# Value products in two halves and ahead of the transposes, row-wise weight splits and tile-wise stage entry in a hybrid attention and expert block

### What does this kernel compute?

```python
# FoX, per head and block of 128 queries
s = q @ k.T * scale + F[q] - F[k]          # causal, meta keys included
p = softmax(s)
o_a = p @ v
# SWA: window of 128, ALiBi slopes, one sink logit per head
o_b = softmax(concat(s_window, sink))[..., :-1] @ v
mix = sigmoid(ga) * (o_a @ w_fox_out) + sigmoid(gb) * (o_b @ w_swa_out)
hres = hres + mix @ w_out
h2 = rmsnorm(hres)
hres = hres + top4_of_32_expert_ffn(h2)    # clamped SwiGLU, biases
```

### What does the change do?

Four things are done in the attention and the stage behind it.

1. FoX value products: key blocks with an even number add into partitions 0 to 63 of bank 7, those with an odd number into partitions 64 to 127. After a group of four units ScalarE copies the half that is not the head's own to `token_major`, and VectorE's store adds the head's own half to it.
2. TensorE's order in a unit: scores of unit u+2, value products of unit u-1, transposes of unit u. The wait for `V` stands before the first value product instead of before the first scores.
3. The weight splits in FoX are done in rows of 128x512, four for each engine and weight, in units (3, 5, 6, 7) and (9, 11, 13, 15) of every 16.
4. At the entry of the output stage `T_hi` and `T_lo` are cut by token tile (first the four FoX columns of all tiles, then the four SWA columns), and TensorE waits per tile. The first four output units of VectorE are interleaved with the SWA cuts, and `take("mix")` and one split change place.

```diff
+        def split_hi_row(act, n, k):
...
+            ins = act.activation(whi[n % RING][:, k, 0:w], raw[n % RING][:, k, 0:w], ACT.Copy)
...
+        pv_count = [0]
+        for _, blocks in att_jobs:
+            pv_count.append(pv_count[-1] + min(2, len(blocks)))
+
+        HI_UNITS, LO_UNITS = (3, 5, 6, 7), (9, 11, 13, 15)
...
+                    def other_half(u):
+                        h, i = att[u]
+                        tiles = groups[0] if i in groups[0] else groups[1]
+                        rows, other = (EVEN, ODD) if h % 2 == 0 else (ODD, EVEN)
+                        act.wait_ge(s_pv, pv_count[jobs_of[u][-1] + 1])
...
+                            ins = act.activation(token_major[rows, h // 2, tiles[at] * P:(tiles[at] + n) * P],
+                                                 bank(7)[other, at * P:(at + n) * P], ACT.Copy)
+                            at += n
+                        ins.then_inc(s_half, 1)
...
-                        if u % 8 == 2 and u // 8 < RING:
-                            split_hi(act, N_PROJ + u // 8)
...
+                        if u % 16 in HI_UNITS:
+                            split_hi_row(act, N_PROJ + u // 16, HI_UNITS.index(u % 16))
+                        if u % GROUP == 0 and u:
+                            other_half(u - 1)
...
-                        dve.wait_ge(s_pv, jobs_of[u][-1] + 1)
+                        dve.wait_ge(s_half, u // GROUP + 1)
...
-                            ins = dve.tensor_copy(token_major[rows, h // 2, tiles[at] * P:(tiles[at] + n) * P],
-                                                  bank(7)[rows, at * P:(at + n) * P])
+                            dst = token_major[rows, h // 2, tiles[at] * P:(tiles[at] + n) * P]
+                            ins = dve.tensor_tensor(dst, dst, bank(7)[rows, at * P:(at + n) * P], ALU.add)
...
-                        if u % 8 == 2 and u // 8 < RING:
-                            split_lo(dve, N_PROJ + u // 8)
...
+                        if u % 16 in LO_UNITS:
+                            split_lo_row(dve, N_PROJ + u // 16, LO_UNITS.index(u % 16))
...
+                        if j == 0:
+                            pe.wait_ge(s_kv, 16 * 2)
                         job_done(pe, j)
-                        rows = slice(HD * (h % 2), HD * (h % 2) + HD)
+                        n_keys = len(key_blocks(h, i))
...
-                            ins = pe.matmul(bank(7)[rows, at * P:(at + 1) * P], V[0:n, tile, h * HD:(h + 1) * HD],
-                                            probsT[j % PT_RING][0:n, m, :], start=(b == 0),
-                                            stop=(b == len(key_blocks(h, i)) - 1))
-                        ins.then_inc(s_pv, 1)
+                            ins = pe.matmul(bank(7)[ODD if b % 2 else EVEN, at * P:(at + 1) * P],
+                                            V[0:n, tile, h * HD:(h + 1) * HD], probsT[j % PT_RING][0:n, m, :],
+                                            start=(b < 2), stop=(b >= n_keys - 2))
+                            if m >= len(blocks) - 2:
+                                ins.then_inc(s_pv, 1)
...
-                    pe.wait_ge(s_kv, 16 * 2)
                     scores(0)
                     scores(1)
...
+                        for j in jobs_of[u - 1] if u else []:
+                            value_products(j)
                         pe.wait_ge(s_norm, u + 1)
                         for j in jobs_of[u]:
                             turn(u, j)
-                        for j in jobs_of[u - 1] if u else []:
-                            value_products(j)
...
-                    for k in range(KT):
-                        act.activation(T_hi[:, k, :], token_major[:, k, :], ACT.Copy).then_inc(s_T_act, 1)
+                    for ks in (FOX_K, SWA_K):
+                        for t in range(TT):
+                            act.activation(T_hi[:, ks, tile_cols(t)], token_major[:, ks, tile_cols(t)],
+                                           ACT.Copy).then_inc(s_T_act, 1)
...
-                    for k in range(KT):
-                        dve.wait_ge(s_T_act, k + 1)
-                        dve.tensor_tensor(T_lo[:, k, :], token_major[:, k, :], T_hi[:, k, :].bitcast(f32),
-                                          ALU.subtract).then_inc(s_T_dve, 1)
+                    for t in range(TT):
+                        cut(0, t)
+                    for u in range(4):
+                        unit(u)
+                        for t in (2 * u, 2 * u + 1):
+                            cut(1, t)
...
-                            pe.wait_ge(s_T_dve, KT if kind == "swa" else FW // P)
+                        if u < 2 * TT:
+                            pe.wait_ge(s_T_dve, u + 1)
```

More of the change, by code:

```diff
@@ L217, in split_lo, with split_lo_row @@
                               whi[n % RING][:, :, 0:w].bitcast(f32), ALU.subtract).then_inc(s_lo, 1)
+        def split_hi_row(act, n, k):
+            if k == 0:
+                act.wait_ge(s_raw[n % RING], raw_done[n])
+                act.wait_ge(s_used, n - RING + 1)
+            w = sub_width(n)
+            ins = act.activation(whi[n % RING][:, k, 0:w], raw[n % RING][:, k, 0:w], ACT.Copy)
+            if k == HK - 1:
+                ins.then_inc(s_hi, 1)
+        def split_lo_row(dve, n, k):
+            if k == 0:
+                dve.wait_ge(s_hi, n + 1)
+            w = sub_width(n)
+            ins = dve.tensor_tensor(wlo[n % RING][:, k, 0:w], raw[n % RING][:, k, 0:w],
+                                    whi[n % RING][:, k, 0:w].bitcast(f32), ALU.subtract)
+            if k == HK - 1:
+                ins.then_inc(s_lo, 1)
         SUBS = 12
@@ L729, in block_kernel @@
         s_den = sem("s_den")
+        s_half = sem("s_half")
         s_O = sem("s_O")
@@ L791, in wide_ring @@
                 return (N_JOBS + 2 * w + a) % PT_RING
+            EVEN, ODD = slice(0, HD), slice(HD, 2 * HD)
             def job_done(eng, j):
@@ L854, in wide_store @@
                                        ACT.Copy).then_inc(w_O, 1)
+                    def other_half(u):
[3 more added lines that the diff above has]
+                        act.wait_ge(s_pv, pv_count[jobs_of[u][-1] + 1])
+                        at = 0
+                        while at < GROUP:
+                            n = 1
+                            while at + n < GROUP and tiles[at + n] == tiles[at] + n:
+                                n += 1
+                            ins = act.activation(token_major[rows, h // 2, tiles[at] * P:(tiles[at] + n) * P],
+                                                 bank(7)[other, at * P:(at + n) * P], ACT.Copy)
+                            at += n
+                        ins.then_inc(s_half, 1)
                     exponential(0)
                     for u in range(N_UNITS):
-                        if u % 8 == 2 and u // 8 < RING:
-                            split_hi(act, N_PROJ + u // 8)
                         if u + 1 < N_UNITS:
@@ L867, in _ @@
                             if j >= PT_RING:
-                                act.wait_ge(s_pv, j - PT_RING + 1)
+                                act.wait_ge(s_pv, pv_count[j - PT_RING + 1])
                             act.activation(probsT[j % PT_RING][:, 0:n, :],
@@ L880, in _ @@
                             else:
-                                act.wait_ge(s_pv, N_JOBS + old + 1)
+                                act.wait_ge(s_pv, pv_count[N_JOBS + old + 1])
                             act.activation(probsT[wide_ring(w, a)][:, :, :],
                                            bank(5 + a).rearrange("p (b q) -> p b q", b=4), ACT.Copy).then_inc(w_pt_act, 1)
+                        if w == 0:
+                            other_half(N_UNITS - 1)
                         if w >= 2:
@@ L1197, in job @@
                 return 2 * turns.index((kind, t))
+            FOX_K, SWA_K = slice(0, FW // P), slice(FW // P, KT)
+            N_CUT = 2 * TT
             with nc.Block() as block:
@@ L1292, in take @@
                             j = job(kind, t) + g
-                            dve.wait_ge(s_T_act, KT + j + 1)
+                            dve.wait_ge(s_T_act, N_CUT + j + 1)
                             dve.tensor_tensor(T_lo[:, g * 4:g * 4 + 4, tile_cols(t)],
@@ L1304, in unit @@
                         if kind == "fox":
-                            if half == 0 and t == 0:
-                                dve.wait_ge(s_T_dve, KT)
+                            if half == 0:
+                                dve.wait_ge(s_T_dve, TT if t < FW // P else N_CUT)
                             dve.tensor_tensor(dst, mix_bank(u), side[u % SIDE][:, :], ALU.mult).then_inc(s_o3, 1)
@@ L1364, in slots_of_tile, with cut @@
                                 step(dve.tensor_tensor(ex[:, t, :], ex[:, t, :], tok_gate[:, :, t, c], ALU.subtract))
-                    for k in range(KT):
-                        dve.wait_ge(s_T_act, k + 1)
```

(23 more changed lines are left out.)

### Where does the old version spend its time?

How to read it: one execution, slowest core, us unless ns; L and a number is a source line. 1 busy time by engine, 2 the same in 40 slices (tenths; PEclk the granted TensorE clock), 3 DMA queues, 4 the chain that set the end, 5 groups by cost and what they waited for, 6 DMA issues and landing times.

```text
span 2612.4 us, 44326 instructions
## 1 busy us (share of the span) xinstructions
PE 2437.6 (93%) x15950; PEld 1892.0 (72%) x15951; DVE 1696.0 (65%) x2249; ACT 1266.4 (48%) x1545; POOL 284.7 (11%) x181
## 2 busy tenths in 40 slices
PE   5999999799996979699999999999999999999997
PEld 4877787566665758567777777777777777777775
DVE  5341400045578445768787787789979997788776
ACT  4232311134457023446565565576656665556555
POOL 1000000000000100012112012111102111121211
PEclk9899999879999999799999999999999999999998
DMA  6122211400001423369698797699969997788768
GB/s 203 50 71 88 89 63 49 162 27 18 18 25 62 144 76 118 129 212 357 226 330 294 245 324 270 229 372 369 345 226 380 359 321 242 273 309 315 265 229 284
DMA packets 236709, 533.35 MB, mean 204 GB/s; under 512 B 15259, under 2 KB 33979, under 8 KB 236507
## 3 DMA queue, kind: packets, MB, share of 16 engines
q1 hardware_dynamic: 195472, 455.83, 48.1%
q0 software_dynamic: 18352, 57.95, 8.7%
q10 hardware_dynamic: 22811, 18.58, 2.2%
HBM read 486.74 MB, written 45.57 MB: 204 GB/s over the span
## 4 chain that ended last, share of the span: by engine, by line
PE 35%; DVE 11%; issue 7%; ACT 2%; DMA 2%; DVEq 1%; ACTq 0%; POOL 0%; SPq 0%; POOLq 0%
PE psum L258 8%; PE psum L259 8%; PE psum L260 8%; PE psum L2032 5%; DVE wlo L1895 4%; DVE mlo L1895 2%; PE psum L1986 2%; DMA raw<-w_up_dram 2%; ACT mhi L1742 1%; PE psum L2009 1%; PE psum L2016 1%; DVE up_part L1910 1%; DVE gate_part L1901 1%; DVE gate_part L1906 1%; DVEq L1599 1%
## 5 line engine op out<-in xcount | busy, mean ns | idle before, releaser
L1895 DVE TENSOR_TENSOR wlo<-raw,whi 128x2048 fp32r<-128x2048 f32 x256 | 585.0, 2285 | 116.7 <-ACT whi L1742 114.7
L1742 ACT ACTIVATE whi<-raw 128x2048 fp32r<-128x2048 f32 x256 | 487.4, 1911 | 192.4 <-DMA raw<-w_up_dram 152.0
L1895 DVE TENSOR_TENSOR mlo<-mraw,mhi 128x2048 fp32r<-128x2048 f32 x128 | 292.5, 2285 | 62.0 <-ACT mhi L1742 62.0
L258 PE MATMUL psum<-whi,xT_hi 128*128 128x512 f32 x768 | 311.7, 406 | 0.0
L259 PE MATMUL psum<-wlo,xT_hi 128*128 128x512 f32 x768 | 305.6, 398 | 0.0
L260 PE MATMUL psum<-whi,xT_lo 128*128 128x512 f32 x768 | 305.4, 398 | 0.0
L1742 ACT ACTIVATE mhi<-mraw 128x2048 fp32r<-128x2048 f32 x128 | 241.5, 1913 | 22.4 <-DMA mraw<-w_down_dram 20.7
L258 PE MATMUL psum<-whi,hT_hi 128*128 128x512 f32 (+3 forms) x600 | 235.8, 393 | 1.2 <-PE psum L260 1.2
L259 PE MATMUL psum<-wlo,hT_hi 128*128 128x512 f32 (+3 forms) x600 | 233.7, 389 | 0.0
L260 PE MATMUL psum<-whi,hT_lo 128*128 128x512 f32 (+3 forms) x600 | 231.6, 386 | 0.0
L258 PEld LDWEIGHTS psum<-whi,xT_hi 128*128 128x128 f32 x768 | 145.7, 190 | 38.6 <-issue 8.3
(11 more groups left out here) (280 smaller groups left out, 4720.0 us busy)
## 6 DMA issues: line engine op xcount, KB each, us to landing
raw<-w_up_dram SPq DMA_DIRECT2D x196, 1024.0 KB, 7.4
mraw<-w_up_dram SPq DMA_DIRECT2D x66, 1024.0 KB, 8.4
raw<-w_down_dram SPq DMA_DIRECT2D x64, 1024.0 KB, 7.7
mraw<-w_down_dram SPq DMA_DIRECT2D x64, 1024.0 KB, 6.5
raw<-w_in_dram SPq DMA_DIRECT2D x16, 1024.0 KB, 6.1
gate_d<-stage ACTq DMA_DIRECT2D x32, 256.0 KB
side<-gate_d POOLq DMA_DIRECT2D x32, 256.0 KB, 3.0
xin<-x_dram POOLq DMA_DIRECT2D x8, 512.0 KB, 4.3
```

The lines of the kernel that those rows point to most:

```text
L258: pe.matmul(dst, x_hi, w_hi, start=first, stop=False)
L1742: act.activation(mhi[m % MRING][:, :, :], mraw[m % MRING][:, :, :], ACT.Copy).then_inc(m_hi, 1)
L1895: dve.tensor_tensor(mlo[m % MRING][:, :, :], mraw[m % MRING][:, :, :], mhi[m % MRING][:, :, :].bitcast(f32), ALU.subtract).then_inc(m_lo, 1)
```

### How fast was the old version?

| | |
|---|---|
| median of 3 runs | 2613.96 us (2605.72 to 2624.93) |
| profiled execution, its own time | 2614.18 us |
| span of its profile | 2612.4 us, mean granted clock 0.964 |
| busy over the span | PE 93%, DVE 65%, ACT 48%, POOL 11% |
| 510 to 540 us | PE 27.67 us busy, granted clock 0.52 |
| 600 to 660 us | PE 56.29, DVE 35.44, ACT 26.66 us busy, clock 0.94 |
| 660 to 720 us (FoX) | PE 59.37, DVE 33.77, ACT 26.52 us busy, clock 1.00 |
| 800 to 810 us (SWA) | PE 7.52, DVE 9.64, ACT 7.72 us busy, clock 1.00 |
| PE's waits in 520 to 760 us | transposes for the normalise 4.6 us in 3 waits, for probsT copies 1.8 us in 7 |

### What was predicted before the run?

The prediction took TensorE to bound the FoX stage and summed 42 (50 less 8 for waits) + 6 + 3 + 4 = 55 us saved, giving 2559 us, range 2540 to 2592.

### Did it help?

The edit cost 2.5% of the run time.

| | before | after |
|---|---|---|
| median | 2611.23 us (2605.72 to 2624.93, 4 runs) | 2680.01 us (2673.05 to 2681.49, 4 runs) |
| ratio | | 1.025, 95% interval 1.0205 to 1.0295: slower |
| profiled execution, its own time | 2614.18 us | 2678.64 us |
| span, mean granted clock | 2612.4 us, 0.964 | 2676.9 us, 0.916 |

The account below looks back on a forecast made before the run.

Parts of the forecast that it names:

- TensorE bounds FoX: FoX stage, 660 to 720 us: TensorE is busy 59.4 us, VectorE 33.8 and ScalarE 26.5, so TensorE sets the pace.
- 8 us for new waits: FoX: 8 us taken back for new waits, as TensorE nears VectorE, and for the halves' extra copies; net 42 us.
- Halves save 71 ns a product, 50 us: FoX value products: alternating halves overlap as in SWA (139 ns against 68 each); 704 x 71 ns = 50 us saved.
- The new order gives VectorE and ScalarE time: FoX units: products ahead of transposes give VectorE's normalise and ScalarE's exponential time to finish; no separate size given.
- The wait for V, 6 us: Before FoX's first scores: the 16.0 us wait moves later, since first units need only kT and qT; 6 us gained.
- Row-wise splits, 3 us: FoX weight splits: rows instead of 2 us blocks remove most of the transposes' 4.6 us normalise wait; 3 us gained.
- The stage entry, 4 us: Output stage entry: tile-wise cuts instead of four whole columns let TensorE start some 4 us earlier.
- The strongest way to the other side: FoX: halves don't overlap, or products wait about 1 us for probsT, 64 units losing 64 us; total 2625 us.

### Why was the prediction wrong?

**The main cause.** TensorE's clock stood at 0.50 (1.2 GHz) through FoX but for 7 us, the last 293 us of it without a break, so FoX took 341.1 us instead of 247.0. That +94 us is more than the 30 us that everything else gave. It takes two parts of the change together, the value products in two halves (instead of all those of a unit in the one half of its head) and their place ahead of the transposes: with both the kernel took 2680.0 us, with the halves and the old order 2575.7, with one half, a plain copy and the new order 2559.0, and with one half and the old order 2568.3.

The halves need a store in two steps (ScalarE's copy, then VectorE's add). With the products moved ahead, TensorE waits for it some 1.2 us at the start of a group of four units (with the transposes first the longest such wait was 0.4 us), and in or just behind such waits the clock fell. With the stores and their wait left out, and TensorE's instructions the same, FoX took 193.0 us at a clock of 1.00 from 516 us on. The wait alone isn't enough: with one half, the new order and the same two-step store, TensorE had 14 waits of 1.00 to 1.23 us, the clock fell at one of them and was back in 3.4 us, and the kernel took 2579.7 us. In halves, a fallen clock stayed down: for 293 us in the changed kernel, for 212 us with the wait for V put back, and for the 155 us to the end of FoX where the halves began with the third head.

Why the products in halves keep it down isn't shown. At 0.50 TensorE waited for the store only 0.88 us in 44, and with the old order the clock stayed at 0.50 until 584 us with no wait from 510 to 570, so waits aren't the likely reason. Nor do halves always hold it: the first rise in FoX came at 516, 518 and 523 us in three runs with halves and the new order, but at 546 us in the changed kernel, without a wait for the store before it. Some 15 us of the gap between 341.1 and 193.0 us (half of those 30 us, an estimate) thus can't be laid to the wait.

**TensorE bounds FoX: right.** The prediction had TensorE set the pace of FoX. Its busy time fills nearly all of that stage in every run. But busy time isn't speed: the busy share of the stretch from 553 us on was 98% at half the clock. The prediction counted instructions at the full clock and held that clock fixed (the terms of 50 us saved and 8 us for new waits both rest on it), though the profile before had shown stretches at 0.52, 0.78 and 0.93 in the same stage. This is the step that failed: the clock was at 0.50 in 334 of the 341 us.

**Halves save 71 ns a product, 50 us: too high.** The prediction took the pace of SWA's products over to FoX. At full clock a value product went from 141 ns (50.92 us for 362, with one half and the two-step store) to 101 ns (45.10 us for 445, in halves without stores), not to the 68 ns of SWA. That is 40 x 704 = 28 us; FoX at full clock was 26 us shorter with halves and no stores than with one half (193.0 to 219.0). The Trainium skill, "TensorEngine Tiling (Array Packing)", section "Theoretical Speedup", gives up to 2x for a dimension of 64 or less; this kernel's FoX reached 1.4x, its SWA products stand at 68 ns.

**8 us for new waits: mostly the wrong place, and the wrong price.** The prediction named the halves' extra copies but looked for waits on ScalarE's `probsT` copies; the kernel after has 0.2 us of them on its transposes. The wait that mattered was for the store at a group's start, 6.4 us in 7 waits. As idle time it costs 6.4 us. As the trigger of the clock it cost far more: with the wait shortened to 0.72 to 0.90 us, by leaving a group's first products behind the transposes, the kernel took 2565.9 us, 114 less.

**The new order gives VectorE and ScalarE time: not shown.** With one half it was worth 9 us (2568.3 to 2559.0), but the waits that it was meant to remove came to only 0.7 us for the normalise with the old order, and those for `probsT` were 1.8 us in both. FoX was 11.9 us shorter, and about 6 of these are the clock, which rose at 517 instead of 530 us (an estimate, half of 13 us). With halves the order cost 104 us (2575.7 to 2680.0).

**The wait for V, 6 us: right way, a little low.** The wait before the first scores went from 16.0 to 8.3 us. FoX started 8.7 to 10.6 us earlier, of which 0.9 to 2.8 us are projections that ended earlier. With the wait put back the changed kernel took 2681.6 us, only 1.6 more: there the clock was up for 14 us early in FoX.

**Row-wise splits, 3 us: too low.** With one half and the old order FoX was 16.1 us shorter than before. The waits for the normalise went from 4.6 to 0.7 us, and the clock no longer fell, as it had at 566 and 603 us after waits of 1.54 us; no run has the row-wise splits alone. The falls that sank the change had been there in the kernel before, and were priced as idle time.

**The stage entry, 4 us: right.** It was 4.4 (5.87 to 1.50 us between ScalarE's first cut and TensorE's start). Not priced at all was what this fourth part does behind the entry: TensorE's waits for `T_lo` there went from 16.3 us to 2.6, and the stage's products from 227 to 207 us. Whether the interleaved cuts or the moved `take` and split did it, no run shows.

**The strongest way to the other side** named halves that don't overlap or waits for `probsT`. Neither occurred. The halves overlapped in part, and the total that it gave, 2625 us, wasn't far enough out.

The Trainium skill, "TensorE: Matmul & The Clock Gate", section "A second HAM failure mode: psum-queue depth-cycling", describes a kernel in which short idle times between groups of matmuls make the clock swing between its levels. The fall after a wait of 1.2 us agrees. Here, with the products in halves, the clock then didn't swing but stayed low, for 155 and for 293 us.

### What carries over to other kernels?

Before pricing a saving on TensorE, look at the granted clock of that stage by stretches: if it dips and comes back in the kernel before, the stage may be near an edge, and a wait of a microsecond may cost many times its length. Matmuls that overlap do the same work in less time, and a stage that runs at half clock may then not find its way back up; judge such a change by the clock and by the length of a unit, not by busy time. Effects measured apart don't add up when both act on the same clock: alone, the halves cost 7 us and the new order gained 9, and together they cost 112.

### What did the runs show of the hardware?

- The clock fell from 1.00 to 0.50 in or within 2 us after single TensorE waits of 1.15 to 1.22 us amid otherwise dense work (at 553 us in the kernel after, at 537 and 755 us with V's wait put back, at 623 us with halves from the third head on, at 693 us with one half and the two-step store), and of 1.54 us in the kernel before (at 566 and 603 us). Not each such wait did it: one in 14 of 1.00 to 1.23 us with one half and the two-step store, one in four with halves from the third head on, two in three of 1.54 us before. After the 14 waits of 0.72 to 0.90 us of the run with a group's first products behind the transposes it didn't fall in the profiled execution.
- From 0.50 it rose mostly within blocks of value products. With one half it was back 3.4, 7 and 17 us after a fall. In halves it stayed down for 212 us, or to the end of FoX (155 and 293 us); with the old order it stood at 0.50 until 584 us, though TensorE didn't idle at all from 510 to 570 us.
- The first rise in FoX came at different times, 516, 518 and 546 us, in three runs with halves and the new order whose TensorE instructions were the same until the first of these rises.
- At 0.50 TensorE's busy share says nothing of it: 286.96 of 293 us busy.
- 128x64 by 128x128 float32 products into alternating halves of a bank took 101 ns each in FoX against 141 in one half, at full clock.
